# Final RMS norm: the scaling of two of five tiles split between GpSimd and ScalarE

**Profile.** The page is one execution under the profiler, slowest core; times in us unless marked ns, Lnnn a source line. Parts: engine busy times, 40 slices in busy tenths (PEclk is TensorE's granted clock), DMA queues, the critical chain, the costliest instruction groups (busy, mean ns, idle before and its releaser), DMA issues.

```text
span 1376.6 us, 30415 instructions
## 1 busy us (share of the span) xinstructions
PE 1218.3 (89%) x13325; PEld 772.6 (56%) x13325; DVE 470.5 (34%) x1160; ACT 280.3 (20%) x709; POOL 153.5 (11%) x211
## 2 busy tenths in 40 slices
PE   6987999958999999859998899998886999999981
PEld 4443445547777777635444444444546777777760
DVE  5668543251000000214355752336734000000024
ACT  2122342110000000012345531224310000000003
POOL 1211120010000000110112321111001000000101
PEclk9999999968999999989999999899976999999996
DMA  9200130069999999962001400121118999999954
GB/s 310 19 6 2 35 152 31 16 237 356 358 398 397 392 396 414 404 230 107 23 8 38 166 12 20 46 77 65 47 51 287 384 361 407 391 394 405 413 235 153
DMA packets 73427, 283.73 MB, mean 206 GB/s; under 512 B 20205, under 2 KB 21277, under 8 KB 65098
## 3 DMA queue, kind: packets, MB, share of 16 engines
q1 hardware_dynamic: 56190, 237.94, 44.9%
q0 software_dynamic: 9216, 31.11, 6.4%
q10 hardware_dynamic: 7884, 12.65, 2.7%
HBM read 257.20 MB, written 24.48 MB: 205 GB/s over the span
## 4 chain that ended last, share of the span: by engine, by line
PE 59%; DMA 12%; issue 8%; DVE 7%; POOL 2%; ACT 1%; SPq 0%; POOLq 0%; ACTq 0%; DVEq 0%
PE bank L1162 21%; DMA slot<-in_moe_w 11%; PE bank L864 9%; PE bank L1178 8%; PE bank L1088 6%; PE bank L1021 2%; PE bank L988 2%; PE bank L1147 2%; PE bank L997 2%; POOL slot L2150 1%; PE bank L1059 1%; PE bank L887 1%; DMA arena<-normed_rows,arena 1%; DMA arena<-expert_rows,arena 1%; PE bank L1099 1%
## 5 line engine op out<-in xcount | busy, mean ns | idle before, releaser
L1162 PE MATMUL bank<-arena,slot 128*64 128x96 f32 x8192 | 358.5, 250 | 19.1 <-DMA slot<-in_moe_w 12.5
L1162 PEld LDWEIGHTS bank<-arena,slot 128*64 128x64 f32 x8192 | 349.7, 139 | 27.0 <-DMA slot<-in_moe_w 15.1
L864 PE MATMUL bank<-slot,xT 128*128 128x512 f32 x512 | 237.2, 619 | 3.1 <-DVE stats L1710 2.0
L864 PEld LDWEIGHTS bank<-slot,xT 128*128 128x128 f32 x512 | 99.6, 199 | 121.6 <-issue 117.6
L1971 DVE TENSOR_TENSOR arena<-arena,bank 128x384 f32<-128x384 f32 x32 | 17.7, 554 | 396.3 <-PE bank L1178 198.2
L1178 PE MATMUL bank<-slot,arena 128*32 128x512 f32 x1056 | 138.7, 600 | 0.7 <-issue 0.7
L1088 PE MATMUL bank<-slot,normed 128*128 128x512 f32 x208 | 96.5, 616 | 3.6 <-issue 1.3
L1459 ACT ACTIVATE arena<-bank 128x384 f32<-128x384 f32 x32 | 15.7, 491 | 404.1 <-PE bank L1162 404.1
L1178 PEld LDWEIGHTS bank<-slot,arena 128*32 128x32 f32 x1056 | 38.2, 111 | 68.5 <-issue 64.4
L2188 POOL DMA_INDIRECT arena<-normed_rows,arena x32 | 29.3, 916 | 409.0 <-PE bank L1147 374.3
L1178 PE MATMUL bank<-xT,arena 128*32 128x512 f32 x480 | 71.6, 594 | 0.0
(11 more groups left out here) (191 smaller groups left out, 1143.5 us busy)
## 6 DMA issues: line engine op xcount, KB each, us to landing
slot<-in_moe_w SPq DMA_DIRECT2D x86, 2048.0 KB, 17.9
xT<-in_moe_w SPq DMA_DIRECT2D x10, 2048.0 KB, 23.8
slot<-in_w_in_odd SPq DMA_DIRECT2D x6, 2048.0 KB, 14.3
slot<-in_w_in_even SPq DMA_DIRECT2D x3, 2048.0 KB, 12.9
expert_rows<-arena ACTq DMA_DIRECT2D x32, 192.0 KB, 10.5
slot<-in_w_out_even SPq DMA_DIRECT2D x2, 2048.0 KB, 11.7
normed_rows<-slot POOLq DMA_DIRECT2D x8, 512.0 KB, 2.9
expert_rows<-arena ACTq DMA_DIRECT2D x32, 128.0 KB, 8.4
```

Source lines behind the costliest of these rows:

```text
L864: last = nc.tensor.matmul(b[o:o + wide, 0:n], xT[:, k, P * t + o:P * t + o + wide], w[:, k, 0:n], start=(k == 0), stop=(k == KC - 1))
L1162: last = nc.tensor.matmul(bank[o:o + 64, b, CAP * m:CAP * m + CAP], weights(w[par])[:, k, at_:at_ + 64], xgT[:, par, k, :], start=(k == 0) ...
```

**Old kernel.**

- three runs: 1373.52, 1378.71, 1379.34 us
- median: 1378.71 us
- profiled execution, its time: 1378.68 us
- its span: 1376.6 us
- TensorE busy: 1218.3 us, 89% of the span
- VectorE busy: 470.5 us, 34%
- ScalarE busy: 280.3 us, 20%
- GpSimd busy: 153.5 us, 11%
- mean granted TensorE clock: 0.931

**Computes.**

```python
def rmsnorm(x, g):
    xf = x.astype(jnp.float32)
    y = xf * lax.rsqrt(jnp.mean(xf * xf, axis=-1, keepdims=True) + NORM_EPS)
    return (y * g.astype(jnp.float32)).astype(x.dtype)
...
    y_prompt = rmsnorm(h_p, norm_final)
    y_sample = rmsnorm(h_s, norm_final)
```

**Modification.** For tiles 1 and 3 the step Z is replaced by two. A new step G stands right behind C: GpSimd multiplies `h` by the weights into `fin`. A new step Zg stands where Z stood: ScalarE multiplies `fin` in place by the refined root. Tiles 0, 2 and 4 keep Z on VectorE. The one counter `fin_ready` becomes a semaphore for each tile, and the stores wait for them in the same order as before.

```diff
+GAINED = (1, 3)
...
         if t > 0:
-            out.extend([("X", 4, t - 1), ("Z", t - 1)])
+            out.append(("X", 4, t - 1))
+            out.append(("Zg" if t - 1 in GAINED else "Z", t - 1))
+    out = [s for step in out for s in ([step, ("G", step[2])] if step[0] == "C" and step[1] == 1
+                                       and step[2] in GAINED else [step])]
...
-        fin_ready = sem("fin_ready")
+        fin_ready = [sem(f"fin_ready{t}") for t in range(NT)]
+        gained = sem("gained")
...
-                sp.wait_ge(fin_ready, t + 1)
+                sp.wait_ge(fin_ready[t], 1)
...
+            def step_Zg(t):
+                act.wait_ge(gained, GAINED.index(t) + 1)
+                act.wait_ge(scale_ready, t + 1)
+                nc.scalar.activation(fin[:, t, :], fin[:, t, :], ACT.Copy, scale=rstd[:, 4, t:t + 1])\
+                  .then_inc(fin_ready[t], 1)
...
-                  .then_inc(fin_ready, 1)
+                  .then_inc(fin_ready[t], 1)
...
+            def step_G(t):
+                if t == GAINED[0]:
+                    pool.wait_ge(gfin_in, 16)
+                pool.wait_ge(h_added, NT + t + 1)
+                gtt(fin[:, t, :], h[:, t, :], gfin, ALU.mult).then_inc(gained, 1)
```

More of the change, by code:

```diff
@@ L1540, in _ @@
                     log_and_exp_table()
+                elif kind == "Zg":
+                    step_Zg(*a)
                 elif kind == "lambda":
@@ L2223, in _ @@
                     step_A(*a)
+                elif kind == "G":
+                    step_G(*a)
                 elif kind == "X":
```

**Predicted.** VectorE was taken to bound the last 20 us of the 1376.6 us span, at 3.34 us a tile. Savings of 1.2 + 0.3 = 1.5 us, with nothing added on the path, gave 1377.2 us, between 1373.2 and 1379.8 us.

**Outcome.** Run time stayed within half a per cent, up by 0.29%.

The changed kernel took 1382.25 us (median of 22 runs, 1377.51 to 1386.61); the kernel before, beside it, took 1379.01 us (22 runs, 1371.69 to 1383.25). The medians lie 3.2 us apart; the ratio over all these runs is 1.0029, with a 95% interval from 1.0015 to 1.0043: slower, by about 4 us. The prediction was 1377.2 us, and 1379.8 us at most.

What follows compares the result with a forecast made beforehand.

Steps and rivals of the forecast that it cites:

- beside the path: GpSimd's product for tiles 1 and 3, about 2.4 us each, was to run without lengthening VectorE's chain at the end.
- ScalarE's scaling: In the final norm, ScalarE's scaling of tiles 1 and 3 was to cost about 1.06 us, like a square of that shape.
- the standstill: VectorE stands still while GpSimd multiplies: 2 x 2.4 - 1.5 us more, 1382.0 us; given no chance of its own.
- The gain of 1.5 us: At the kernel's end, two of five final scalings leave VectorE, saving 1.2 + 0.3 = 1.5 us.
- The first of them: Final scaling of tile 1 leaving VectorE: all 1.21 us come off, since tile 3's add can follow tile 1's refinement directly.
- The second: Final scaling of tile 3 leaving VectorE: only 0.3 us saved, since tile 4's refinement needs ScalarE's root of tile 4.
- The handover: Between ScalarE's root of tile 4 and VectorE's refinement of it: a few hundredths of a us.

**Why the prediction was wrong.**

**The main cause.** GpSimd's product, counted as lying beside the path, stands in it. It reads two tensors from SBUF for 2.34 us, and a VectorE operation with two tensor inputs in SBUF that is reached meanwhile waits until it ends. VectorE reached one right away: the second of the four small operations that refine the root of the tile before, y times m times y on one number a row. It took 2.29 and 2.22 us in place of 0.22, together 4.07 us, on the one chain that sets the end. With the product taken away from the changed kernel and ScalarE's scaling kept (the weights left out in these two tiles), both were back at 0.22 us, and the stretch from the second tile's add to the end took 16.43 us instead of 20.51 (before: 17.79), the whole 0.9988 of the time of before (0.9971 to 1.0004). With the product alone added to the kernel before, that stretch took 21.82 us and the whole 1.0038 of that time (1.0021 to 1.0055).

**What kind of wait it is.** With two fills of GpSimd, which only write, in place of the product, the same operation took 0.22 us inside a fill. With the root's refinement written as tensor-by-scalar operations, these ran through beside the product in 0.15 to 0.27 us, and the wait moved into the final scaling behind them, which took 2.60 us instead of 1.29. So on VectorE's side it needs two tensor inputs from SBUF, and on GpSimd's side more than writing; the runs do not tell the product's reading from its arithmetic.

The Trainium skill's page "SBUF — State Buffer", section "Who interferes with whom", says this as a rule: "A DVE instruction with two SBUF inputs contends with a GpSimd instruction that reads SBUF", and not with one that only writes. The rows of this case agree: 2.29 us beside the product, 0.22 us beside the fill. The same page of the Trainium skill, section "SBUF: two separate sides", says that whichever of the two starts first has the shared ports for its whole instruction. Each product here began before the operation that it held (in the changed kernel by 0.07 and 0.15 us); the other order is not looked at here.

**Where the prediction failed.** The step that failed is that what is added lies beside the path. It placed GpSimd's work by time alone: begun at 1360.1, done by 1362.5, wanted at 1365.2. The size was right (2.34 us against 2.4 expected), and both products were done before ScalarE wanted them; what VectorE does in those microseconds was not looked at. The prediction did name the standstill as the strongest way to a slower kernel, at 2 x 2.4 - 1.5 = 3.3 us more and 1382.0 us, and the kernel took 1382.25. So near a hit is partly luck: each wait was 2.0 to 2.1 us and not 2.4, the gain was smaller too, and the two together make 2.72 us. The standstill was left out of the range, whose top of 1379.8 us came from the spread of runs alone. It had no chance of its own either, since 1382.0 us is still within 0.5% of before, and no row was searched for it.

**The trace of before held a sign of it.** In its stickbreaking stage (one of the attentions) GpSimd rotates keys beside VectorE's work on heads of one size. The timeline at 796 us, with GpSimd at rest, and at 803 us, beside the rotation (L2091):

```profile
796.36 0.45 DVE L1699 SCALAR_TENSOR_TENSOR slot<-slot 32x288 f32<-32x288 f32 x1
...
796.73 0.44 DVE L1727 SCALAR_TENSOR_TENSOR slot<-slot 32x288 f32<-32x288 f32 x1
...
802.82 1.62 POOL L2091 TENSOR_TENSOR arena<-arena 128x256 f32<-128x256 f32 x2 [4.01 <-DVE arena L1608]
...
803.16 0.69 DVE L1699 SCALAR_TENSOR_TENSOR slot<-slot 32x288 f32<-32x288 f32 x1
...
803.78 0.97 DVE L1727 SCALAR_TENSOR_TENSOR slot<-slot 32x288 f32<-32x288 f32 x1
```

Both operations have two tensor inputs in SBUF, in the same shapes. They took 0.69 and 0.97 us instead of 0.45 and 0.44. No run took the rotation away, so this is a sign of the wait and not a proof.

**What was right.** The gain of 1.5 us from taking two scalings off VectorE: without the product it was 17.79 - 16.43 = 1.36 us. The first of them gave its full 1.2 us, since the add of tile 3 then followed the refinement of tile 1 after 0.03 us. The second gave 0.21 us of the 0.3 expected, because the refinement of the last tile then waits for ScalarE's root: it starts 1.82 us after the square's start, where it was 2.03. The handover I had put at a few hundredths was 0.11 us (1379.70 to 1379.81). ScalarE's scaling took 1.13 us against about 1.06 expected, and that of tile 3 ended at 1380.74, before the last scaling at 1381.85. The sum was thus near in each term it had; it lacked one of 4.07 us.

**What stays open.** The stretch at the end accounts for 2.72 us; the measured ratio means about 4 us, with an interval from 2 to 6. The difference is no more than the measurement leaves free, and no run looked for another part of it. Whether the product's reading or its arithmetic holds VectorE was not separated either.

**What to carry to other kernels.**

A product of two tensors in SBUF that moves from VectorE to GpSimd is free only if VectorE, while it runs, does nothing on the critical path with two tensor inputs from SBUF; otherwise the first such operation waits for what is left of it, be it a single number a row. Here 2.56 us of VectorE's work were traded for 4.07 us of its waiting, and a later start would probably have met the next add or scaling on VectorE, which take two tensors too; no run tried one. Before such a move, list what the other engine does in that window, and look in the trace at hand for one line whose longest execution is far above its median while GpSimd computes.

**What the runs showed that I had not expected.**

- A short operation is held as a long one is: one on 128x1 operands took 2.29 us and ended 0.02 us after the product, one on 128x1024 operands took 2.60 us and ended 1.08 us after it. An operation that waits counts as busy in the profile: VectorE's busy time rose by 1.6 us with two instructions fewer.
- About 0.2 us of a held operation seem to be hidden in the wait: after the product's end the scaling took 1.08 us and the operation on 128x1 0.02 us, where they take 1.29 and 0.22 us by themselves.
- GpSimd fills 128x512 in 0.53 us, and the two VectorE operations with two inputs that fell into fills took 0.22 and 0.16 us, as with GpSimd at rest.
